# Group norm: squares added on GpSimd, the first group inside the last scan step, and two gate units ahead of the scan

### Which function is being tuned?

```python
u = h @ w_in                      # [pool_in | z | xBC | dt | gate_a | gate_b]
xbc = silu(causal_conv(xbc))      # 24 tiles of 128 channels
y = ssd_scan(...)                 # 4 groups, 8 heads each; state carried from chunk to chunk
y = (y + d_skip * xs) * silu(z)
yg = y.reshape(b, L, 4, 512)
y = yg * rsqrt(mean(yg * yg, -1) + EPS) * norm_w
merged = sigmoid(g_a) * (a_out @ w_branch_a) + sigmoid(g_b) * (y @ w_branch_b)
```

### What was edited?

The first two gate units (six thirds) are issued on TensorE ahead of the scan; in the first six scan steps one third is left, in the others two as before. GpSimd adds the four tiles of squares into one, in two additions, and `group_sum` has one matmul per chunk for four. The first group's sum, variance and spread move into the last scan step. In branch B the sum of the next group comes after the first half of the second unit, `y_norm` and `y_low` are grouped differently over the pieces, and the first matmuls of a group wait for each low part by itself.

```diff
--- before.py
+++ after.py
@@ -662,6 +662,12 @@
                 pool.wait_ge(edge_v, g * 2 + q + 1)
                 pool.dma_start(ssm_out[q][g], state_out[q][:, :, :]).then_inc(edge_store[q], 16)
 
+            def square_sums(g):
+
+                for q, (n, after) in enumerate(((2, 4), (1, 5))):
+                    pool.wait_ge(ysq_ready, 6 * g + after)
+                    pool.tensor_tensor(ysq[:, 0:n, :], ysq[:, 0:n, :], ysq[:, n:2 * n, :], ALU.add).then_inc(ysq_ready, 1)
+
             for g in range(GROUPS):
                 for k in range(3):
                     causal(g, 0, k)
@@ -672,8 +678,9 @@
                 with pool.Fori(1, 3) as j:
                     for k in range(3):
                         causal(g, j, k)
+                if g == GROUPS - 1:
+                    square_sums(0)
                 store_state(0, g)
-            store_state(1, GROUPS - 1)
 
             def tokens_rms(g):
                 if g:
@@ -685,6 +692,7 @@
                         .then_inc(rms_pow, 1)
 
             tokens_rms(0)
+            store_state(1, GROUPS - 1)
 
             pool.wait_ge(tails_v, 2)
             for q, k in enumerate((3, 6)):
@@ -713,6 +721,8 @@
                 pool.wait_ge(y_store[k], 12 * 16)
             pool_in(0)
             for g in range(GROUPS):
+                if g < GROUPS - 1:
+                    square_sums(g + 1)
                 pool_out(2 * g)
                 pool_in(2 * g + 1)
                 if g < GROUPS - 1:
@@ -899,7 +909,18 @@
             act.wait_ge(pads, 6)
 
 
-            def conv_tile(n_, v, ahead=True):
+            def copy_third(b, q):
+                v, n = divmod(q, 3)
+                o, w = SUBS[n]
+                if n == 0:
+                    act.wait_ge(gp_store[v], b * 16)
+                act.wait_ge(mm["ssd"], b * 6 + q + 1)
+                act.activation(gp[v][:, o:o + w], PS[:, n, 0:w], ACT.Copy).then_inc(mm_free["ssd"], 1)
+                if n == 2:
+                    act.wait_ge(mm_free["ssd"], b * 6 + q + 4)
+                    act.dma_start(gp_s[b * 2 + v], gp[v][:, :]).then_inc(gp_store[v], 16)
+
+            def conv_tile(n_, v):
                 act.wait_ge(cv_step, n_ * 4 + 4)
                 for n, (o, w) in enumerate(SUBS):
                     act.wait_ge(mm["xbc"], n_ * 3 + n + 1)
@@ -908,8 +929,7 @@
                     else:
                         act.activation(raw[v][:, 3 + o:3 + SEQ], PS[:, n, 0:SEQ - o], ACT.Copy)
                         act.activation(raw[v][:, 6 + SEQ:6 + T], PS[:, n, SEQ - o:w], ACT.Copy).then_inc(mm_free["xbc"], 1)
-                if ahead:
-                    hi(n_ + 18, v, "xbc", n_ * 3 + 3)
+                hi(n_ + 18, v, "xbc", n_ * 3 + 3)
 
             def conv_silu(n_, v, dst):
                 act.wait_ge(cv_step, n_ * 4 + 12)
@@ -931,11 +951,14 @@
                         conv_silu(m, v, xv[g][i * 2 + v])
             for m in range(16, CT):
                 if m + 1 < CT:
-                    conv_tile(m + 1, (m + 1) % 2, ahead=m + 1 < CT - 1)
+                    conv_tile(m + 1, (m + 1) % 2)
+                if m == CT - 1:
+                    act.sem_inc(mm_free["ssd"], 3)
+                    copy_third(0, 0)
+                    copy_third(0, 1)
                 conv_silu(m, m % 2, bv[(m - 16) // 4][m % 4])
 
-
-            act.sem_inc(mm_free["ssd"], 3)
+            copy_third(0, 2)
             act.wait_ge(cv_store[0], 12 * 32)
             act.wait_ge(cv_store[1], 12 * 32)
             act.wait_ge(z_store[0], 8 * 32)
@@ -953,18 +976,6 @@
                 e.then_inc(decay_ready, 1)
                 act.wait_ge(ssd_b, t)
                 act.activation(c_dec[:, :, :], acs_in[k][:, :, :], ACT.Exp).then_inc(c_decay, 1)
-
...
-
 
             def group_norm(g, piece):
                 v = g % 2
@@ -995,15 +1006,32 @@
                         hi(b * 2 + U_SSD + 2, 0, "ssd", b * 6 + 3)
                     copy_third(b, 2 * k + 1)
 
+            def three_early(j):
+
+                for k in range(3):
+                    decays(0, *((j, k + 1) if k < 2 else (j + 1, 0)))
+                    copy_third(1, 3 * j + k)
+                    if k == 1:
+                        hi(U_SSD + 3 + j, 1 - j, "ssd", 6 + 3 * j)
+
             def group(g, last):
-                with act.Fori(0, 2) as j:
-                    three_chunks(g, j, (g, j + 1, 0))
+                if isinstance(g, int) and g == 0:
+                    for j in range(2):
+                        three_early(j)
+                else:
+                    with act.Fori(0, 2) as j:
+                        three_chunks(g, j, (g, j + 1, 0))
                 if last:
                     group_norm(0, 0)
                 three_chunks(g, 2, None if last else (g + 1, 0, 0))
 
+            copy_third(0, 3)
             decays(0, 0, 0)
-            with act.Fori(0, GROUPS - 1) as g:
+            hi(U_SSD + 2, 0, "ssd", 3)
+            copy_third(0, 4)
+            copy_third(0, 5)
+            group(0, False)
+            with act.Fori(1, GROUPS - 1) as g:
                 group(g, False)
             group(GROUPS - 1, True)
 
@@ -1254,12 +1282,14 @@
 
         @block.tensor
         def _(pe):
-            def thirds(ph, s0, steps):
+            def thirds(ph, s0, steps, ready=None):
 
 
                 for n, (o, w) in enumerate(SUBS):
                     wait_bank(ph, s0, n)
                     for k, (wt, at_) in enumerate(steps):
+                        if n == 0 and ready is not None:
+                            pe.wait_ge(yb_lo, ready + k + 1)
                         for q, (a, b) in enumerate(PASSES):
                             e = pe.matmul(PS[:, n, 0:w], wt[a], at_[b][:, o:o + w],
                                           start=(k == 0 and q == 0), stop=(k == len(steps) - 1 and q == 2))
@@ -1429,11 +1459,13 @@
                                           start=first, stop=not first)
                 e.then_inc(ssd_b, 1)
 
-            def third_of(b, q):
+            def third_of(b, q, before=None):
                 v, n = divmod(q, 3)
                 o, w = SUBS[n]
                 if n == 0:
                     unit_ready(b * 2 + v + U_SSD)
+                if before is not None:
+                    pe.wait_ge(*before)
                 pe.wait_ge(mm_free["ssd"], b * 6 + q + 1)
                 for k in range(KT):
                     for p_, (a, c) in enumerate(PASSES):
@@ -1448,46 +1480,14 @@
                     e = pe.transpose(PS[:, 7, f * P:(f + 1) * P], state[:, 2 * f:2 * f + 2, :], ident[:, :])
                 e.then_inc(edge_t, 1)
 
...
-
             def group_sum(g):
 
-                pe.wait_ge(ysq_ready, 4 * g + 4)
+                pe.wait_ge(ysq_ready, 6 * g + 6)
                 if g:
                     pe.wait_ge(rms_vec, 2 * g)
                 for c in range(NCH):
                     L = CH if c < NCH - 1 else DEC
-                    for f in range(4):
-                        e = pe.matmul(PS[0:L, 3, c:c + 1], ysq[:, f, c * CH:c * CH + L], ones[:, 0:1],
-                                      start=(f == 0), stop=(f == 3))
+                    e = pe.matmul(PS[0:L, 3, c:c + 1], ysq[:, 0, c * CH:c * CH + L], ones[:, 0:1], start=True, stop=True)
                 e.then_inc(gs_mm, 1)
 
             def spread_rms(g):
@@ -1501,9 +1501,51 @@
                                   rms_g[0:L, c:c + 1].broadcast_to([L, P]), ident[0:L, 0:L], start=True, stop=True)
                 e.then_inc(rms_wide, 1)
 
-            group_sum(0)
-            pe.wait_ge(yg_ready, NCH * GROUPS + 3)
-            spread_rms(0)
+            def ssd_step(g, j, k, c, ahead):
+
+                b = g * 3 + j
+                ssd_products(g, j, k, c)
+                if ahead:
+                    ssd_tokens(*ahead)
+                else:
+                    group_sum(0)
+                third_of(b, 2 * k)
+                if c == NCH - 2:
+
+                    state_turn(g, 9)
+                    pe.wait_ge(st_in, g * 16 + 16)
+                    for f in range(4):
+                        e = pe.transpose(PS[:, 5, f * P:(f + 1) * P], state_in[:, f, :], ident[:, :])
+                    e.then_inc(edge_t, 1)
+                if c == NCH - 1:
+                    state_turn(g, 11)
+                if not ahead:
+                    pe.wait_ge(yg_ready, NCH * GROUPS + 3)
+                    spread_rms(0)
+                third_of(b, 2 * k + 1)
+
+            def group(g, last):
+                if isinstance(g, int) and g == 0:
+                    for j in range(2):
+                        for k in range(3):
+                            ssd_products(0, j, k, 0)
+                            ssd_tokens(*((0, j, k + 1) if k < 2 else (0, j + 1, 0)))
+                            third_of(1, 3 * j + k)
+                else:
+                    with pe.Fori(0, 2) as j:
+                        for k in range(3):
+                            ssd_step(g, j, k, 0, (g, j, k + 1) if k < 2 else (g, j + 1, 0))
```

(101 more changed lines are left out.)

### What does the profiler show before the change?

How to read it: one execution, slowest core, us unless ns; L and a number is a source line. 1 busy time by engine, 2 the same in 40 slices (tenths; PEclk the granted TensorE clock), 3 DMA queues, 4 the chain that set the end, 5 groups by cost and what they waited for, 6 DMA issues and landing times.

```text
span 2301.6 us, 37609 instructions
## 1 busy us (share of the span) xinstructions
PE 2175.6 (95%) x14488; PEld 2095.1 (91%) x14488; DVE 1323.3 (57%) x2044; ACT 754.7 (33%) x1235; POOL 132.8 (6%) x185
## 2 busy tenths in 40 slices
PE   3999999997899999989999899999999999999997
PEld 2999999996899999979999798779999999999997
DVE  2677455554566666644557546556566666554554
ACT  4322222222444444421121424223323223234443
POOL 1000000000111111001010000000000000000110
PEclk9999999998899999988899999999999999999999
DMA  7556433333656666733232343434222221295663
GB/s 258 150 170 182 115 87 97 97 96 95 194 176 195 188 187 204 231 100 97 70 112 81 132 152 112 156 109 157 75 67 83 74 92 57 79 310 172 187 187 105
DMA packets 327513, 315.67 MB, mean 137 GB/s; under 512 B 15939, under 2 KB 284165, under 8 KB 326399
## 3 DMA queue, kind: packets, MB, share of 16 engines
q1 hardware_dynamic: 266144, 244.94, 34.7%
q10 hardware_dynamic: 53343, 41.84, 5.7%
q0 software_dynamic: 7936, 27.66, 3.2%
HBM read 235.47 MB, written 78.92 MB: 137 GB/s over the span
## 4 chain that ended last, share of the span: by engine, by line
PE 82%; issue 7%; DVE 6%; ACT 2%; DMA 2%; POOL 1%; ACTq 0%; SPq 0%; DVEq 0%; POOLq 0%
PE PS L1264 27%; PE PS L1611 18%; PE PS L1440 12%; PE PS L1649 9%; PE PS L1556 3%; PE PS L1428 3%; PE PS L1489 2%; PE PS L1421 1%; PE PS L1349 1%; PE PS L1409 1%; DVE ada_sum L1734 1%; DMA x<-h_s 1%; DMA bc_head<-in_d_skip 1%; PE PS L1500 0%; DVE pool_s L2038 0%
## 5 line engine op out<-in xcount | busy, mean ns | idle before, releaser
L1264 PE MATMUL PS<-act_a_hi,w_hi 128*128 128x368 f32 (+1 forms) x1296 | 430.2, 332 | 14.4 <-DVE act_a_lo L1998 9.6
L1264 PE MATMUL PS<-act_a_hi,w_lo 128*128 128x368 f32 (+1 forms) x1296 | 427.5, 330 | 0.0
L1264 PE MATMUL PS<-act_a_lo,w_hi 128*128 128x368 f32 (+1 forms) x1296 | 427.2, 330 | 0.0
L1677 DVE TENSOR_TENSOR w_lo<-w_raw,w_hi 128x1024 fp32r<-128x1024 f32 x94 | 120.4, 1280 | 267.9 <-ACT w_hi L773 267.6
L1264 PEld LDWEIGHTS PS<-act_a_hi,w_hi 128*128 128x128 f32 x1296 | 246.6, 190 | 20.0 <-DVE act_a_lo L1998 10.0
L1264 PEld LDWEIGHTS PS<-act_a_lo,w_hi 128*128 128x128 f32 x1296 | 246.6, 190 | 0.0
L1264 PEld LDWEIGHTS PS<-act_a_hi,w_lo 128*128 128x128 f32 x1296 | 246.4, 190 | 0.0
L1440 PE MATMUL PS<-act_a_hi,w_hi 128*128 128x368 f32 (+1 forms) x576 | 192.5, 334 | 0.0
L1440 PE MATMUL PS<-act_a_lo,w_hi 128*128 128x368 f32 (+1 forms) x576 | 188.9, 328 | 0.0
L1440 PE MATMUL PS<-act_a_hi,w_lo 128*128 128x368 f32 (+1 forms) x576 | 188.6, 327 | 0.0
L1611 PE MATMUL PS<-act_b_hi,blk_hi 128*128 128x272 f32 x640 | 184.3, 288 | 3.2 <-DVE g_val L2189 3.2
(11 more groups left out here) (310 smaller groups left out, 4509.4 us busy)
## 6 DMA issues: line engine op xcount, KB each, us to landing
w_raw<-in_w_in SPq DMA_DIRECT2D x64, 512.0 KB, 4.9
acs_in<-acs_c SPq DMA_DIRECT2D x36, 512.0 KB, 5.7
w_raw<-in_w_ffn_down SPq DMA_DIRECT2D x34, 512.0 KB, 4.1
ada<-in_w_ada SPq DMA_DIRECT2D x16, 1024.0 KB, 5.7
d_raw<-in_w_ffn_down SPq DMA_DIRECT2D x32, 512.0 KB, 4.2
gp_s<-gp ACTq DMA_DIRECT2D x24, 544.0 KB, 4.5
f_s<-g_val POOLq DMA_DIRECT2D x22, 544.0 KB, 3.6
pair_raw<-in_w_ffn_gate SPq DMA_DIRECT2D x10, 1024.0 KB, 6.8
```

What stands on the lines that cost most here:

```text
L1264: e = pe.matmul(PS[:, n, 0:w], wt[a], at_[b][:, o:o + w], start=(k == 0 and q == 0), stop=(k == len(steps) - 1 and q == 2))
L1677: dve.tensor_tensor(w_split[v][1][:, :], w_raw[v][:, :], w_split[v][0][:, :].bitcast(F32), ALU.subtract)\
```

### What were the times without the change?

| what | value |
|---|---|
| time, median of 3 | 2306.92 us (2301.56 to 2308.63) |
| profiled execution, its time | 2303.43 us |
| profiled execution, span | 2301.6 us |
| mean granted TensorE clock | 0.974 |
| PE busy | 2175.6 us (95%) |
| DVE busy | 1323.3 us (57%) |
| ACT busy | 754.7 us (33%) |
| POOL busy | 132.8 us (6%) |

### Faster or slower?

The kernel now needs 1.3% less time.

The changed kernel takes 2275.61 us (median; 2273.99 to 2278.57) against 2307.11 us for the kernel before: a ratio of 0.9866, 95% interval 0.9846 to 0.9886, so 31.5 us faster. The forecast was 2254 us, range 2236 to 2274 us.

A forecast was written before the change was run, and what follows sets the result against it. TensorE was taken to bound both places changed, except for idle gaps and work that moves few columns; 11 + 24 + 6 + 17 - 5 = 53 us off 2306.9 us gave 2254 us, range 2236 to 2274 us.

The forecast's parts named there:

- the additions counted as free: Group sums: the GpSimd adds should finish before TensorE asks for them; no time of their own in the sum.
- 5 us "in all": Scan's end and branch B: three y_norm in one piece may stall evictions, minus 5 us in all.
- The forecast gain in branch B: Branch B: 24 us from three group sums, perhaps 6 us from matmuls behind them, minus 5 us for stalled evictions.
- The three sums: Branch B: some 11 us each, a quarter of the matmuls at full clock 2.5 to 3 us; 24 us saved.
- The half clock behind them: Branch B: matmuls behind the group sums no longer run at half clock, perhaps 6 us more saved.
- The start of the scan: First six scan steps: six times 2.1 us less 2 us for later first products, about 11 us gained.
- The steps with one third: First six scan steps: TensorE needs 7.5 us, but the loop through VectorE holds a step near 9.4 us.
- the first products, put 2 us later: Scan's start: weight split, SiLU behind copies and two thirds ahead put the first products about 2 us later.
- the 11.5 that the sum gave all six: First six scan steps: each taken to last 11.5 us before the change, so 2.1 us gained in each.
- that SiLU's place: Scan's start: the last conv tile's SiLU stands behind copies, part of the about 2 us delay of the first products.
- The end of the scan: Scan's end: first sum, spread and wait fill about 28 us, about 11 us remain; 17 us saved.

### Why was the prediction wrong: faster, but not by as much?

The forecast was 53 us faster; the kernel became 31.5 us faster, to 2275.61 us. The direction was right. Of the 21.5 us that are missing, 18.5 are a cost of the new work on an idle engine, which the forecast left out; 3.5 are missing at the start of the scan, where a queue's order is a cause; the other misses nearly cancel.

**The main cause of the gain: the quartered sums.** The four tiles of squares are added on GpSimd, so the sum over channels takes 18 short matmuls, not 72. One sum fell from about 11 to 2.1 us of TensorE. With the additions undone and four matmuls a chunk put back, all else kept, the kernel took 2299.49 us: additions and short sums together are worth 23.9 us, the larger part of the 31.5. That is what is left of 42.4 us for the short sums (2299.49 against 2257.06 us, both without additions) after the 18.5 us that the additions cost. The rest of the change is worth 8.7 us: it put that kernel 13.3 us ahead at branch B's first matmul, and in branch B the new order with long sums lost 10.5 of them.

**The step that failed: the additions counted as free.** The prediction reasoned that they would finish before TensorE asks for them, and gave them no term of their own (5 us "in all" stood beside them, for VectorE's `y_norm`). TensorE did wait for them only once, for 1.2 us. But while they ran, VectorE's products of two SBUF tiles and its copies inside SBUF stood: 3.41 us for a product of 0.69, 3.74 us for a copy of 0.16. The Trainium skill, "SBUF — State Buffer", section "Who interferes with whom", states that contention comes from the port pair that VectorE and GpSimd share, and that this is an exclusive lock: beside a copy that uses both ports, whichever was issued first keeps the pair for its whole instruction, and the other blocks. The trace agrees for the copies, as the second held copy ended at 1091.74 us and the additions at 1091.71. The delay came back to TensorE in two ways. In the last but one scan step it waited 3.5 us for the state that VectorE updates and then ran below full clock, and the step grew from 13.6 to 18.8 us; in branch B it waited 4.3 and 5.7 us for banks that VectorE empties, and again lost clock behind these waits (0.95 on average over branch B, 0.97 without additions). With the additions left out and all else kept, that step took 13.6 us again, branch B 223.7 us, not 240.8, and the kernel 2257.06 us: the additions cost 18.5 us, and of the waits only 1.2 us are for GpSimd itself. The forecast gain in branch B was 25 us; the kernel without additions shows 23.7 us there (247.4 - 223.7), the changed kernel 6.5. The missing term is VectorE's.

**That 25 and 23.7 us lie close is in part luck**, as three misses in branch B cancel. The three sums shrank from 33.1 to 6.2 us, by 27 and not by 24 us. The half clock behind them, expected to go and to give back 6 us, hardly did: in the 5 us behind each sum the clock was 0.63, 0.50 and 0.60 before, and 0.66 three times after, which makes an estimate of about 1 us in all. And the term of 5 us for three `y_norm` in one piece was too large: the trace has waits of 0.9 us in three groups, 2.7 us.

**The start of the scan: 11 us forecast, 7.5 us measured at the seventh step.** The steps with one third took 9.0 us (9.4 forecast), held by VectorE as forecast: TensorE waits 1.1 us for `mix` in each. But the first products, put 2 us later, came 16.1 us later (596.02 against 579.93). The first step had lasted 18.3 us before, not the 11.5 that the sum gave all six, and took 7.8; so the second began 5.6 us later (603.82 against 598.27), where the sum has it at about the same time. ScalarE works in order: the banks were released only behind the SiLU of conv tile 22, and the last conv tile's SiLU stood behind the copy of the second gate third, from 566.74 us, when VectorE had the tile done (562.60 + 4.14), to 572.98. So the first chunk's loads went out at 577.82 us, 9.0 us later than before (568.82). With the SiLU ahead of the copies, and the first banks released one SiLU earlier, the loads went out 6.8 us earlier and the first products came at 589.35 us, not 596.02. The prediction had named that SiLU's place and priced it too low. The whole kernel took 2271.73 us with this order, 3.9 us less by the medians, but the spreads overlap, so a gain in time is not shown.

**The end of the scan** held: 17 us forecast, 19.4 us measured (38.75 to 19.39 us from the last step's products to the first matmul of branch B).

The terms as measured: 7.5 us at the scan's start, -1.2 over the steps between, -5.3 in the last but one step, 19.4 at the end, 6.5 in branch B, -2.2 behind it (not followed up): 24.7 us of span, where the medians differ by 31.5.

### What carries over to other kernels?

Work moved to an idle GpSimd is not free if VectorE runs copies or two-tile products inside SBUF at that time: ask what VectorE does in those microseconds, and who waits for VectorE. Where the moved work still pays, as here by 23.9 us, the place to try for it is beside VectorE instructions that read PSUM, or where VectorE has nothing that TensorE waits for; no run here moved it. And when matmuls are pulled into a gap, look at what their evacuation stands ahead of in the queue of the engine that ends the gap.

### What did the runs show of the hardware?

- A VectorE instruction held by GpSimd shows in the trace as a long instruction, not as a wait: a copy of 15 columns with 3.74 us. The length of a row against its usual length is the sign.
- Which instructions collide depends on both sides. Beside additions (two reads, one write), products of two SBUF tiles and copies inside SBUF are held. Beside fills (a write only, put in place of the additions), the products keep 0.69 us and a copy is held for the length of a fill, 2.86 us. Sums of a PSUM bank and an SBUF tile (`acc<-PS,acc`) kept their 0.52 us beside both. The same section of the Trainium skill's "SBUF — State Buffer" states that a VectorE instruction with two SBUF inputs collides with a GpSimd instruction that reads, not with one that only writes; the fills agree.
- The two additions of a group, 2176 and 1088 columns, took 7.5 to 7.8 us on GpSimd, where VectorE adds 1117 columns in 1.32 us.
